# Neighbourhood attention on key tiles of 4 grid rows by 32 columns, with 40 query columns each

### Which function is being tuned?

```python
def _neighbourhood_attention(q, k, v, rpb):
    # 8 heads of 64; grid of 32 rows x 64 columns
    rows = s // GRID_W
    kr = min(NA_ROWS_MAX, rows)                            # 8
    r_start = jnp.clip(r_ids - kr // 2, 0, rows - kr)
    row_idx = r_start[:, None] + jnp.arange(kr)[None, :]
    k_rows, v_rows = k5[:, :, row_idx], v5[:, :, row_idx]
    c_start = jnp.clip(c_ids - NA_COLS // 2, 0, GRID_W - NA_COLS)
    col_mask = (c_ids[None, :] >= c_start[:, None]) & (c_ids[None, :] < c_start[:, None] + NA_COLS)   # 16 of 64
    ...
    sc = jnp.einsum('bhrqd,bhrjkd->bhrqjk', q5, k_rows) * (hd ** -0.5)
    sc = jnp.where(col_mask[:, None, :], sc + bias[None], NEG)
    p = jax.nn.softmax(sc, axis=(-2, -1))
    return jnp.einsum('bhrqjk,bhrjkd->bhrqd', p, v_rows)
```

### What does the change do?

A key tile of B is now 4 grid rows by 32 columns (half the grid's width, "ch"), and each tile is met by 40 query columns (0 to 39 for the left half, 24 to 63 for the right) instead of 64. A block has 4 steps instead of 5, and the tiles of a step have 280 to 480 columns in all. The score columns per head and block go from 2304 to 1760 in the inner two blocks and from 2176 to 1520 in the outer two, 8960 to 6560 for a pair. The number of tiles (8 in inner blocks, 6 in outer ones) stays. Keys are written in the new order by their eviction. Values go from the eviction to one of two staging buffers and from there by 8 transfers per group of two tiles (16 KB each, 128 in all, on SyncE's queue) into the new order; the bias table is laid out for the new tiles.

```diff
-NE = 23
-NP = 12
+NE = 36
+NP = 18
+QW = 40
+Q0 = (0, 24)
...
-    def seg(b, t, u0, u1, x):
-        d0 = 2 * t - (8 * b + u0)
-        return (t, u0, u1 - u0 + 1, (6 - d0) if x else (17 - d0))
+    def inner(u0, n, d0):
+        return (u0, n, [(0, n, 7 - d0)])
 
     blocks = []
     for b in range(4):
         if b == 0:
-            segs = [seg(b, 0, 0, 5, 0), seg(b, 1, 0, 7, 0), seg(b, 2, 0, 7, 1), seg(b, 3, 0, 7, 1), seg(b, 4, 5, 7, 0),
-                    seg(b, 5, 7, 7, 0)]
-            packs = [[1], [2], [3], [0, 5], [4]]
+            rows = [[(0, inner(0, 8, 0)), (2, inner(5, 3, 3))], [(1, (0, 8, [(0, 4, 0), (4, 4, 7)]))]]
         elif b == 3:
-            segs = [seg(b, 10, 0, 1, 0), seg(b, 11, 0, 3, 0), seg(b, 12, 0, 7, 1), seg(b, 13, 0, 7, 1),
-                    seg(b, 14, 1, 7, 0), seg(b, 15, 3, 7, 0)]
-            packs = [[2], [3], [4], [5, 0], [1]]
+            rows = [[(6, (0, 8, [(0, 5, 7), (5, 3, 15)])), (5, inner(0, 4, -4))], [(7, inner(1, 7, 3))]]
         else:
-            segs = [seg(b, 4 * b - 2 + j, max(0, 2 * j - 7), min(7, 2 * j + 1), 0) for j in range(8)]
-            packs = [[3], [4, 7], [2, 0], [5, 6], [1]]
+            rows = [[(2 * b, inner(0, 8, 0)), (2 * b - 1, inner(0, 4, -4))],
+                    [(2 * b + 1, inner(1, 7, 3)), (2 * b + 2, inner(5, 3, 3))]]
         steps = []
-        for pk in packs:
-            off = 0
-            st = []
-            for i in pk:
-                t, u0, n, s0 = segs[i]
-                st.append((t, u0, n, s0, off))
-                off += 64 * n
-            steps.append(st)
+        for ch in range(2):
+            for pk in rows:
+                off = 0
+                st = []
+                for g, (u0, n, parts) in pk:
+                    st.append((g, ch, u0, n, off, parts))
+                    off += QW * n
+                steps.append(st)
...
+    def grid(v):
+        return v.rearrange("p (r q) -> p r q", q=64)
+
+    def by_rows(v):
+        return v.rearrange("p (r q) -> p r q", q=QW)
+
+    vstage = [v.rearrange("p (a t n) -> p a t n", a=2, t=2) for v in (
+        at(71168, 2048, BF16), maskA[:, :, :].rearrange("p a n -> p (a n)"))]
...
+                j["stage"] = kp % 2 if moved else None
+                if moved:
+                    j["use"] = 4 * slot + kp // 2
+                    j["mask"] = P.now("mask_A") if slot else 0
+                    P.v_ready[slot, kp] = (kp % 2, 128 * (j["use"] + 1))
+                    P.add("ev", j=j)
+                    P.later(1, lambda: P.add("vmove", j=j))
...
-                j = step(w=w, st=st, b=b, pair=pair, need=need, ncol=st[-1][4] + 64 * st[-1][2])
+                need = max([P.qk_ready[w, 0, b]] + [P.qk_ready[w, 1, t[0] // 2] for t in st])
+                j = step(w=w, st=st, b=b, pair=pair, need=need, ncol=st[-1][4] + QW * st[-1][3])
...
-                for (t, u0, n, s0, off) in j["st"]:
-                    q0 = 512 * j["b"] + 64 * u0
+                for (g, ch, u0, n, off, parts) in j["st"]:
+                    k0, r0 = 1024 * ch + 128 * g, 8 * j["b"] + u0
                     for h in range(2):
-                        m = e.matmul(bank(SB + h)[:, off:off + 64 * n],
-                                     lhsT=k_[h * 64:(h + 1) * 64, 128 * t:128 * t + 128],
-                                     rhs=q_[h * 64:(h + 1) * 64, q0:q0 + 64 * n], start=True, stop=True)
+                        m = e.matmul(by_rows(bank(SB + h)[:, off:off + QW * n]), lhsT=k_[h * 64:(h + 1) * 64, k0:k0 + 128],
+                                     rhs=grid(q_[h * 64:(h + 1) * 64, :])[:, r0:r0 + n, Q0[ch]:Q0[ch] + QW],
+                                     start=True, stop=True)
...
-                pe.wait_ge(s_aev, a["need_v"])
+                for i_, n_ in a["need_v"]:
+                    pe.wait_ge(s_vmoved[i_], n_)
...
-                    for k_, (t, u0, n, s0, off) in enumerate(st):
+                    for k_, (g, ch, u0, n, off, parts) in enumerate(st):
                         for h in range(2):
+                            t = 2 * g + ch
                             lt = twos[:, 0:64] if den else vAs[a["hf"]][:, t, (2 * jj + h) * 64:(2 * jj + h + 1) * 64]
-                            m = e.matmul(bank(DB if den else NB)[h * 64:(h + 1) * 64, 64 * u0:64 * (u0 + n)], lhsT=lt,
-                                         rhs=ps[j["ip"]][:, h, off:off + 64 * n], start=(a["si"] == 0 and k_ == 0),
-                                         stop=(a["last"] and k_ == len(st) - 1), skip_group_check=True)
+                            m = e.matmul(grid(bank(DB if den else NB)[h * 64:(h + 1) * 64, :])[:, u0:u0 + n, Q0[ch]:Q0[ch] + QW],
+                                         lhsT=lt, rhs=by_rows(ps[j["ip"]][:, h, off:off + QW * n]),
+                                         start=(a["si"] == 0 and k_ == 0), stop=(a["last"] and k_ == len(st) - 1),
+                                         skip_group_check=True)
...
+                    dst = vAs[j["slot"]][:, 2 * j["kp"]:2 * j["kp"] + 2, :]
+                    if j["stage"] is not None:
+                        act.wait_ge(s_mask, j["mask"])
+                        act.wait_ge(s_vmoved[j["stage"]], 128 * j["use"])
+                        dst = vstage[j["slot"]][:, j["stage"]]
...
-                    if dil == 1:
+                    if j["grid"]:
+                        dst = dst.rearrange("p (x r q) -> p x r q", x=2, q=32)[:, :, 8 * tb:8 * tb + 8, :]
+                        o = o.rearrange("p (r x q) -> p x r q", x=2, q=32)
+                    elif dil == 1:
...
+                    for s_ in s_vmoved:
+                        act.wait_ge(s_, 512)
...
-                for (t, u0, n, s0, off) in j["st"]:
-                    pv_ = ps[j["ip"]][:, :, off:off + 64 * n].rearrange("p h (w q) -> p h w q", q=64)
-                    m = e.tensor_tensor(out=pv_, in0=pv_, in1=ebr[pair % 2][:, :, s0:s0 + n, :], op=ALU.mult)
+                for (g, ch, u0, n, off, parts) in j["st"]:
+                    for (r0, nr, s0) in parts:
+                        pv_ = ps[j["ip"]][:, :, off + QW * r0:off + QW * (r0 + nr)].rearrange("p h (w q) -> p h w q", q=QW)
+                        m = e.tensor_tensor(out=pv_, in0=pv_, in1=ebr[pair % 2][:, :, NP * ch + s0:NP * ch + s0 + nr, :],
+                                            op=ALU.mult)
...
+            elif kind == "vmove":
+                j = a["j"]
+                g = j["kp"]
+                sp.wait_ge(s_aev, j["aev"])
+                sp.wait_ge(s_pv, j["vfree"])
+                for ch in range(2):
+                    for r in range(4):
+                        p0 = 64 * (r % 2) + 32 * ch
+                        e.dma_start(out=vAs[j["slot"]][32 * r:32 * r + 32, 2 * g + ch, :],
+                                    in_=vstage[j["slot"]][p0:p0 + 32, j["stage"], r // 2, :]).then_inc(s_vmoved[j["stage"]], 16)
...
+    entries = [(d0, False) for d0 in (4, 3, 2, 1)] + [(d0, True) for d0 in range(3, -8, -1)] + [(d0, False) for d0 in (-5, -6, -7)]
+    outp = np.full((4, 32, 8, 2, NP, QW), NEG, np.float32)
+    for ch in range(2):
+        kc = 32 * ch + np.arange(32)
+        qc = Q0[ch] + np.arange(QW)
+        start = np.clip(qc - 8, 0, 48)
+        ok = (kc[:, None] >= start[None, :]) & (kc[:, None] < start[None, :] + 16)
+        dc = np.clip(kc[:, None] - qc[None, :], -15, 15) + 15
+        for w, (d0, masked) in enumerate(entries):
+            for i in range(4):
+                dr = d0 + i
+                if abs(dr) > 7 or (masked and not -4 <= dr <= 3):
+                    continue
+                for h in range(8):
+                    outp[i, :, h, ch, w, :] = np.where(ok, rpb[h, dr + 7][dc], NEG)
...
```

More of the change, by code:

```diff
@@ L230, in build @@
     mbias = din("mbias", [128, 24])
-    rpbg = din("rpbg", [128, 8, NE * 64])
+    rpbg = din("rpbg", [128, 8, NE * QW])
     c_ident = din("c_ident", [128, 128], BF16)
@@ L282, in build @@
     rt = [at(53248 + 2048 * k, 2048, F32) for k in range(2)]
-    ebr = [at(o, 5888, BF16).rearrange("p (h w q) -> p h w q", h=2, w=NE) for o in (36864, 48896)]
+    ebr = [at(o, 5760, BF16).rearrange("p (h w q) -> p h w q", h=2, w=NE) for o in (36864, 48896)]
     rps = [at(o, 3072, F32) for o in (42752, 45824)]
@@ L318, in build @@
     s_set = sem("consts_set")
+    s_vmoved = [sem("v_moved%d" % i) for i in range(2)]
     s_x = [sem("x_loaded%d" % i) for i in range(NX)]
@@ L398, in build, with v_half @@
     subs = [(hf, g, jj) for hf in range(2) for g in AORD[hf] for jj in range(2)]
-    def v_half(wname, slot, kp, u, tok, tiles, last, st):
+    def v_half(wname, slot, kp, u, tok, tiles, last, st, moved=False):
         def f():
@@ L411, in f @@
                 j["vfree"] = P.v_free.get((slot, kp), 0)
-                P.v_ready[slot, kp] = j["aev"]
-                P.add("ev", j=j)
+                j["stage"] = kp % 2 if moved else None
[5 more added lines that the diff above has]
+                    P.later(1, lambda: P.add("vmove", j=j))
+                else:
```

(27 more changed lines are left out.)

### Where does the old version spend its time?

How to read it: one execution, slowest core, us unless ns; L and a number is a source line. 1 busy time by engine, 2 the same in 40 slices (tenths; PEclk the granted TensorE clock), 3 DMA queues, 4 the chain that set the end, 5 groups by cost and what they waited for, 6 DMA issues and landing times.

```text
span 998.7 us, 17834 instructions; the slowest of 8 cores (982.1 to 998.7 us)
## 1 busy us (share of the span) xinstructions
PE 948.0 (95%) x6160; PEld 475.1 (48%) x6160; DVE 424.6 (43%) x636; ACT 487.3 (49%) x736; POOL 194.7 (19%) x190
## 2 busy tenths in 40 slices
PE   3896999999999999999999899999999999999996
PEld 2563646655556655544444333343444444444443
DVE  3523235655432664444434254554222222222376
ACT  5744674444566444566666556665222222222333
POOL 0100000000210000211112132333453343333200
PEclk9997999999999999999999999999999999999999
DMA  9974522324434145642343822426271060100295
GB/s 233 259 111 110 112 54 54 75 51 89 81 65 84 39 83 105 141 102 63 61 71 59 147 52 37 68 43 107 33 175 37 0 128 0 33 11 2 90 325 196
DMA packets 46807, 89.62 MB, mean 90 GB/s; under 512 B 16256, under 2 KB 25472, under 8 KB 46080
## 3 DMA queue, kind: packets, MB, share of 16 engines
q1 hardware_dynamic: 38368, 58.07, 22.9%
q0 software_dynamic: 8352, 30.41, 18.6%
HBM read 100.71 MB, written 8.55 MB: 109 GB/s over the span
## 4 chain that ended last, share of the span: by engine, by line
PE 78%; DMA 10%; SPq 4%; DVE 3%; ACT 3%; issue 3%; POOL 0%; DVEq 0%; ACTq 0%; POOLq 0%
PE psall L1001 28%; PE psall L1096 15%; PE psall L979 8%; PE psall L1107 8%; PE psall L1121 6%; PE psall L1028 4%; PE psall L1054 3%; DMA scr_f<-cB 3%; DMA arena<-arena 2%; PE psall L1014 2%; PE psall L1039 2%; DMA cB<-arena 2%; ACT za L1149 1%; DMA accn<-x 1%; SPq L1485 1%
## 5 line engine op out<-in xcount | busy, mean ns | idle before, releaser
L1001 PE MATMUL psall<-hT,ring 128*128 128x512 bf16 x1568 | 371.8, 384 | 1.5 <-DVE hT L1294 1.5
L1001 PEld LDWEIGHTS psall<-hT,ring 128*128 128x128 bf16 x1568 | 143.3, 98 | 180.2 <-issue 30.2
L1210 ACT ACTIVATE pt<-psall 128x1024 bf16<-128x1024 f32 (+3 forms) x176 | 167.9, 954 | 40.7 <-PE psall L1014 24.4
L1096 PE MATMUL psall<-hT,ring 128*128 128x512 bf16 x736 | 173.9, 379 | 0.0
L1238 ACT ACTIVATE arena<-psall,mb_sb 128x512 f32<-128x512 f32 x92 | 63.4, 689 | 177.0 <-PE psall L1096 174.7
L1372 DVE SCALAR_TENSOR_TENSOR arena<-arena,psall 128x512 f32<-128x512 f32 x96 | 65.7, 687 | 178.8 <-PE psall L1107 153.9
L1179 ACT ACTIVATE arena<-psall 128x512 bf16<-128x512 f32 x128 | 76.6, 599 | 109.5 <-PE psall L1001 109.5
L979 PE MATMUL psall<-ring,hT 128*128 128x256 bf16 x1024 | 123.9, 277 | 5.4 <-DVE hT L1294 5.3
L979 PEld LDWEIGHTS psall<-ring,hT 128*128 128x128 bf16 x1024 | 105.2, 115 | 20.0 <-issue 10.2
L1096 PEld LDWEIGHTS psall<-hT,ring 128*128 128x128 bf16 x736 | 72.0, 98 | 86.9
L1324 DVE TENSOR_TENSOR pt<-pt,maskA 128x896 bf16<-128x896 bf16 (+1 forms) x80 | 54.7, 685 | 114.0 <-ACT pt L1210 114.0
(11 more groups left out here) (96 smaller groups left out, 847.8 us busy)
## 6 DMA issues: line engine op xcount, KB each, us to landing
ring<-w_in POOLq DMA_DIRECT2D x44, 512.0 KB, 6.4
out<-hT SPq DMA_DIRECT2D x16, 512.0 KB, 3.8
arena<-arena SPq DMA_DIRECT2D x96, 64.0 KB, 2.6
accn<-x SPq DMA_DIRECT2D x8, 512.0 KB, 13.1
accd<-x SPq DMA_DIRECT2D x8, 512.0 KB, 15.5
accd<-scr_a SPq DMA_DIRECT2D x8, 512.0 KB, 6.8
arena<-scr_f SPq DMA_DIRECT2D x32, 128.0 KB, 3.2
arena<-scr_f SPq DMA_DIRECT2D x16, 256.0 KB, 5.4
```

The source lines that it names most:

```text
L1001: m = e.matmul(o, lhsT=wv[:, c, col:col + 128], rhs=hT[:, c, j["tb"] * 512:(j["tb"] + 1) * 512], start=(c == 0), stop=(c == 7))
L1096: m = e.matmul(bank(b0), lhsT=wv[:, c, a["nc4"] % 2 * 128:a["nc4"] % 2 * 128 + 128], rhs=hT[:, c, sl], start=(c == 0), stop=(c == 7))
L1210: e.activation(out=ps[j["ip"]][:, :, lo:hi], in_=sv[:, :, lo:hi], func=AF.Exp, scale=sc_c if kind == "scoreC" else 0.125).then_inc(s_exp, 1)
```

### How long did it take before?

| | us |
|---|---|
| median of 2 runs | 1000.32 (999.85 to 1000.79) |
| the profiled execution's own time | 999.75 |
| span of its slowest core | 998.7 |
| PE busy | 948.0 (95%) |
| ACT busy | 487.3 (49%) |
| DVE busy | 424.6 (43%) |
| POOL busy | 194.7 (19%) |

### What did the forecast say?

TensorE, busy 95% of the span, was taken to bound branch B. The sum was 1000 - 15 + 6 + 2 = 993 us, put at 991 because the projection banks may absorb some stalls; range 977 to 1008.

### Did it help?

Change in run time: +2.4%.

The changed kernel takes 1022.17 us (median of 11 runs, 1013.54 to 1029.63), the kernel before beside it 996.22 us: ratio 1.0243, 95% interval 1.021 to 1.0277. It is slower by 2.4%. Each ratio leaves out the runs in which some cores were slower at a lower granted clock than the others, so it differs a little from the ratio of the medians. The profiled execution took 1020.55 us, its slowest core 1019.5 us.

What follows compares the result with a forecast made beforehand.

Steps and rivals of the forecast that it cites:

- The gain of the tiles: TensorE in branch B: 28,800 fewer columns save 12 us at full rate, one step fewer per block 3 us; 15 us counted.
- the sum with the spacing of products in the trace, 14.6 + 3 us: TensorE in branch B: up to 14.6 us for fewer columns at 0.13 us per 256, plus 3 us for fewer steps.
- The moves at the end of branch A: Last two windows of branch A: ScalarE's evictions and exponentials wait for moves, 3 us per window seen by TensorE, 6 us.
- The moves inside branch B: Pairs 0 and 1: moves ahead of the denominators' transfers make VectorE's reciprocal hold up its masks at times, 2 us.
- 6 + 2 us: Cost of the moves: 6 us in branch A's last two windows, 2 us at reciprocals in pairs 0 and 1.
- The prediction's own sentence on the other side: 87 us of moves on SyncE's queue delay evictions and reciprocals, or 40-column rows run slow: 1022 us; over 2% slower: 0.08.

### Why was the prediction wrong?

The prediction was 991 us; the kernel took 1022.17 us, 2.4% slower than before, where a small gain was forecast.

**The main cause** is the number of transfers that SyncE's queue has to issue: 128 of them at mostly 0.62 to 0.68 us each, in a queue that works in order and also carries the rotary scatters of branch A and the denominators of branch B. With the same bytes moved by 2 transfers per group instead of 8, the kernel took 0.989 of the time before instead of 1.024; with the same 8 transfers issued by GpSimd, 0.990; with the moves alone on the old tiles, 1.030; with the tiles alone, 0.986.

**The gain of the tiles: right.** 15 us were forecast: 12 us for 28,800 columns fewer, taken at the full rate, and 3 us for 16 steps fewer. Undisturbed blocks take 15.3 us instead of 16.4, 18 us for 16 of them. That is nearer to the sum with the spacing of products in the trace, 14.6 + 3 us. Branch B without the moves is 14.8 us shorter and the kernel 1.45% faster, as VectorE's longer waits take some of the 18 us back. Products on rows of 40 columns ran without a visible loss.

**The moves at the end of branch A: right mechanism, size off by four.** The prediction said that evictions would wait for one of two staging buffers and put 3 us per window, 6 us in all. Branch B's first score came 23 us later. Three things were left out. The backlog of the queue was not added up: the prediction itself had 5.4 us of issue per group and a group every 2.5 to 3 us, so the queue falls behind with each of the window's four groups. It issued 32 transfers in 21.7 us, and the third and fourth evictions waited 11 us per window in sum. The scatter of the last window stands in the same queue and went out at 399 us, at 382 us where the bytes moved in fewer transfers; the prediction did not name it, and TensorE waited 7.2 us for it on the slowest core, 4.0 us in the mean of the cores. With four staging buffers in branch A no eviction of values waited, and yet branch B started only 7 us earlier, because the wait for the scatter then rose to 10.7 us. And the stops are followed by work at half the clock: TensorE's waits up to branch B rose by 16 us, the start by 23. The products right after the two stops took about 3 us more than at the full clock (16 projections 4.9 us instead of 3.7 after the second); an estimate from the granted clock, 0.86 over 50 us, puts 7 us at most to it. The remainder is open.

**The moves inside branch B: right mechanism, size off by five.** 2 us were forecast for reciprocals that hold up VectorE's masks. With the moves of the second half alone, branch B was 10 us longer than without moves. The prediction went by the landing time of the denominators' transfers, 4.7 us in the kernel before; in the changed one it is 3.1 us in the median (up to 7.5 us at the stop at the end of pair 1), so that landing did not grow as a rule. What grew was the time until they are issued: the moves' 5 to 7 us of issue stand ahead of them in four blocks of each pair, and the reciprocals waited up to 14.2 us on the slowest core. The tiles have a share in it that was not priced: VectorE's wait at the reciprocals rises from 9.0 to 23.8 us with the tiles alone, where a block is 1.1 us shorter and has one step fewer (that this is why was not tried).

**The step that failed** is thus the term "6 + 2 us" of the sum, what the moves cost: it is 38 us between the changed kernel and the one with the tiles alone (medians of the cores' spans: 1013.7 and 976.1 us). The prediction's own sentence on the other side, the moves holding up both the evictions and the reciprocals, gave 1022 us, and that is the time; slower by over 2% stood at 8%. That the two agree to the microsecond is luck, as no sum led to the 1022. The prediction had the right numbers (0.68 us per issue, 8 per group, two windows of four groups), but put 3 us per window without adding them up over the four groups, and did not follow what else stands in the queue.

The Trainium skill's Perfetto Trace Analysis, section "Optimizing DMA Performance", names a kernel bound on the issuing sequencer when its track is solid with DMA slices; the trace agrees for the window in question, in which SyncE's track is solid from 377.22 to 400.5 us. The Trainium skill's Perfetto Trace Analysis, section "DMA Optimizations", says that balancing the transfers over the engines that can issue them may then help; here it did, with the moves issued by GpSimd. The Trainium skill's DMA: Bandwidth & Descriptors, section "Issuing engines are not separate DMA queues", says that starting transfers from several engines saves only sequencer time, "which is usually small relative to the DMA itself". Here the measurement decides: 0.62 to 0.68 us of issue stands against a median of 2.2 to 2.9 us to landing, and taking the 128 issues from SyncE's queue brought the kernel from 1.024 to 0.990 of the time before.

Left open: the rest after branch B's last score is 2 us longer in every kernel with the new tiles (3 us in the changed one); no run separates that. The moves cost 27 us on the old tiles and 38 us on the new ones, and why was not tried. Branch B is 5 us shorter with the moves on GpSimd than without any; the reciprocals wait less there (13.0 against 23.8 us), and why was not tried. The wait of ScalarE for bias loads behind the moves (2.4 us in the mean) was not tried alone, and neither was the same number of moves on SyncE's queue with the scatter and the denominators ahead of them, which would part the order in the queue from the number of issues.

### What carries over to other kernels?

Price added transfers by their issue time in the window in which they come, not over the kernel: four groups of 8 small transfers, 0.68 us each, filled 22 us of the queue. Then list what stands behind them in that queue and which engine waits for it in order; a queue full of work that nobody is in a hurry for delays the one transfer that somebody is. First use fewer and larger transfers or an idle engine's queue; more staging buffers took away their own wait and gained 0.4% of the time, within the noise.

### What did the runs show of the hardware?

- A transfer within SBUF of 32 partitions by 512 bytes takes mostly 0.62 to 0.68 us to issue on SyncE's queue (up to 0.86 us in the mean of a group of 8) and 0.49 us on GpSimd's; one of 128 partitions takes 0.71 us on SyncE's. The issue cost goes with the number of transfers, hardly with their size.
- TensorE's products read or write rows of 40 columns out of 64 (in SBUF and in PSUM) without a visible loss: the block of B shrank by 1.1 us for 600 columns less in each of three products, where 256 columns take 0.13 us.
- After stops of TensorE of 7 to 9 us its granted clock fell to 1.2 GHz for some microseconds: a group of 8 products took 3.5 us instead of 1.83. In the mean over the cores the clock went from 0.992 to 0.976, which is at most 16 us of a span of 1000 (an estimate from the two means), beside waits of TensorE that grew by 29 us.
